# Expert loop: half of the channels of the gathered rows turned by VectorE in 32x32 blocks

## The diff under test

PE makes four transposes of each step in place of eight, for channels 0 to 511, into one bank, and ScalarE copies it as before. Channels 512 to 1023 are turned by VectorE with 16 instructions, each of which moves four 32x32 blocks straight from the gathered rows into `xgT`. Eight of them stand ahead of `hidden` and eight behind it in VectorE's order. Each step of a round has its own `xgT` now: two of the three lie in the memory of `g.xT`, which the shared expert reads before and which the folding of results loads into afterwards, so there are waits for those. The rows of the gate and up weights are put in the order that the blocks need when the weights are laid out on the host.

```diff
--- before.py
+++ after.py
@@ -29,6 +29,8 @@
 FIRST = 0
 NLIST = 10
 TABLES = 5
+QP = P // 4
+BEFORE = 8
 
 
 class Part:
@@ -112,7 +114,7 @@
         xy = s.sb("xy", [P, 2 * STEPS, D])
         xg = [xy[:, k, :] for k in range(STEPS)]
         y = [xy[:, STEPS + k, :] for k in range(STEPS)]
-        xgT = s.sb("xgT", [P, KC, P])
+        own_xgT = s.sb("xgT", [P, KC, P])
         sil, hid, hidT = s.sb("sil", [P, DE]), s.sb("hid", [P, DE]), s.sb("hidT", [P, HC, P])
         hot = s.sb("hot", [P, NT, P], BF16)
         hot2 = [s.sb(f"hot2_{h}", [P, NT, P], BF16) for h in range(2)]
@@ -124,19 +126,20 @@
 
         pair = 2 * D
         flat_xT = g.xT[:].rearrange("p k t -> p (k t)")
+        xgT = [flat_xT[:, k * KC * P:(k + 1) * KC * P].rearrange("p (k t) -> p k t", k=KC) for k in range(STEPS - 1)] + [own_xgT[:, :, :]]
         two_rows = lambda a, q: a[:, q * pair:(q + 1) * pair].rearrange("p (r d) -> p r d", r=2)
         pieces = [two_rows(flat_xT, 0), two_rows(flat_xT, 1), two_rows(wide, 3), two_rows(weights, 0),
                   two_rows(weights, 1), two_rows(wide, 0), two_rows(wide, 1), two_rows(wide, 2),
                   two_rows(weights, 2), two_rows(weights, 3), two_rows(weights, 4), two_rows(weights, 5),
                   xy[:, 0:2, :], xy[:, 2:4, :], two_rows(weights, 6), two_rows(weights, 7)]
-        place = xgT
+        place = own_xgT
         tok = s.sb("tok", [P, 2])
         zeros = xg[0]
 
         early = xy[:, STEPS:2 * STEPS, :].rearrange("p r d -> p (r d)")
         scores, biased, rest, sel, gate, pos = [early[:, q * NT * E:(q + 1) * NT * E].rearrange("p (i e) -> p i e", i=NT) for q in range(6)]
         posT, selT, gateT = [early[0:E, 6 * NT * E + q * SEQ:6 * NT * E + (q + 1) * SEQ] for q in range(3)]
-        flat_xgT = xgT[:].rearrange("p k t -> p (k t)")
+        flat_xgT = own_xgT[:].rearrange("p k t -> p (k t)")
         rw = flat_xgT[:, 0:KC * E].rearrange("p (c e) -> p c e", c=KC)
         gleft = flat_xgT[:, KC * E:KC * E + NT * NBT].rearrange("p (i b) -> p i b", i=NT)
         rb = s.sb("rb", [P, E])
@@ -174,10 +177,10 @@
         gu_landed = [s.sem(f"gu_landed{j}") for j in range(SLOTS)]
         dn_landed = [s.sem(f"dn_landed{j}") for j in range(SLOTS)]
         hot_ready, list_done, idx_ready, listed_ready = s.sem("hot_ready"), s.sem("list_done"), s.sem("idx_ready"), s.sem("listed_ready")
-        kept, xT_done, cleared = s.sem("kept"), s.sem("xT_done"), s.sem("cleared")
+        kept, xgT_ready, cleared = s.sem("kept"), s.sem("xgT_ready"), s.sem("cleared")
+        xT_done, xT_a = s.sem("xT_done"), s.sem("xT_copied_act")
         gathered = [s.sem(f"gathered{k}") for k in range(STEPS)]
         scattered = [s.sem(f"scattered{k}") for k in range(STEPS)]
-        xT_a, xT_v = s.sem("xT_copied_act"), s.sem("xT_copied_dve")
         gu_done, silu_ready, hid_ready = s.sem("gu_done"), s.sem("silu_ready"), s.sem("hid_ready")
         hidT_done, hidT_ready, dn_done = s.sem("hidT_done"), s.sem("hidT_ready"), s.sem("dn_done")
         y_a, y_v = s.sem("y_act"), s.sem("y_dve")
@@ -277,6 +280,10 @@
             for t, last in rounds(sp):
                 b = step_no(t, 0)
                 if last:
+                    sp.wait_ge(gu_done, b + STEPS - 1)
+                    sp.sem_inc(loading, 1)
+                    sp.wait_ge(xgT_ready, b + STEPS)
+                    sp.sem_inc(loading, 1)
                     sp.wait_ge(xT_done, b + STEPS)
                     sp.sem_inc(loading, 1)
                     for k in (2, 1):
@@ -341,6 +348,7 @@
             def gather_next(t, k):
                 b = step_no(t, k)
                 pool.wait_ge(idx_ready, b + STEPS + 1)
+                pool.wait_ge(xgT_ready, b + 1)
                 pool.wait_ge(xT_done, b + 1)
                 gather(b + STEPS, k)
 
@@ -459,10 +467,9 @@
                 pe.wait_ge(gathered[k], 16 * uses(t, k) + 16)
                 if begun(b):
                     pe.wait_ge(xT_a, b)
-                    pe.wait_ge(xT_v, b)
-                for n in range(KC):
-                    mm = pe.transpose(bX[n // 4][:, (n % 4) * P:(n % 4 + 1) * P],
-                                      xg[k].rearrange("t (k c) -> t c k", c=KC)[:, n, :], c["ident"])
+                for n in range(KC // 2):
+                    mm = pe.transpose(bX[0][:, n * P:(n + 1) * P],
+                                      xg[k][:, 0:D // 2].rearrange("t (k c) -> t c k", c=KC // 2)[:, n, :], c["ident"])
                 mm.then_inc(xT_done, 1)
 
             def gate_up(t, k):
@@ -473,16 +480,16 @@
                 else:
                     pe.wait_ge(gu_landed[2], 16 * t + 16)
                     pe.wait_ge(gu_landed[3], 16 * uses(t, k) + 16)
+                pe.wait_ge(xgT_ready, b + 1)
                 pe.wait_ge(xT_a, b + 1)
-                pe.wait_ge(xT_v, b + 1)
                 if begun(b):
                     pe.wait_ge(hid_ready, b)
                 for n in range(KC):
                     if not paired(t, k):
-                        mm = pe.matmul(bG[:, :], xgT[:, n, :], wgu[j][:, :, n, :], start=(n == 0), stop=(n == KC - 1))
+                        mm = pe.matmul(bG[:, :], xgT[k][:, n, :], wgu[j][:, :, n, :], start=(n == 0), stop=(n == KC - 1))
                     else:
                         for h in range(2):
-                            mm = pe.matmul(bG[HP * h:HP * h + HP, :], xgT[:, n, HP * h:HP * h + HP], wgu[2 + h][:, :, n, :],
+                            mm = pe.matmul(bG[HP * h:HP * h + HP, :], xgT[k][:, n, HP * h:HP * h + HP], wgu[2 + h][:, :, n, :],
                                            start=(n == 0), stop=(n == KC - 1))
                 mm.then_inc(gu_done, 1)
 
@@ -693,8 +700,13 @@
                 act.activation(hidT[:].rearrange("p c t -> p (c t)"), bH[:, 0:DE], ACT.Copy).then_inc(sh_hidT_ready, 1)
 
             def copy_rows(t, k):
-                act.wait_ge(xT_done, step_no(t, k) + 1)
-                act.activation(xgT[:, 0:4, :].rearrange("p k t -> p (k t)"), bX[0][:, :], ACT.Copy).then_inc(xT_a, 1)
+                b = step_no(t, k)
+                act.wait_ge(xT_done, b + 1)
+                if begun(uses(t, k)):
+                    act.wait_ge(gu_done, b - STEPS + 1)
+                elif k < STEPS - 1:
+                    act.wait_ge(sh_gu_done, NT)
+                act.activation(xgT[k][:, 0:KC // 2, :].rearrange("p c t -> p (c t)"), bX[0][:, :], ACT.Copy).then_inc(xT_a, 1)
 
             def silu(t, k):
                 b = step_no(t, k)
@@ -837,9 +849,21 @@
                 dve.tensor_copy(rows[k][:], idx[k][:, 1:2])
                 dve.tensor_copy(sgate[k][:], listed[k][:, 2:3]).then_inc(kept, 1)
 
-            def copy_rows(t, k):
-                dve.wait_ge(xT_done, step_no(t, k) + 1)
-                dve.tensor_copy(xgT[:, 4:8, :].rearrange("p k t -> p (k t)"), bX[1][:, :]).then_inc(xT_v, 1)
+            def turn_rows(t, k, first=0, end=16):
+
+                b = step_no(t, k)
+                if first == 0:
+                    dve.wait_ge(gathered[k], 16 * uses(t, k) + 16)
+                    if begun(uses(t, k)):
+                        dve.wait_ge(gu_done, b - STEPS + 1)
+                    elif k < STEPS - 1:
+                        dve.wait_ge(sh_gu_done, NT)
+                for n in range(first, end):
+                    a, q = n // 4, n % 4
+                    last = dve.transpose(xgT[k][QP * q:QP * q + QP, KC // 2:, QP * a:QP * a + QP],
+                                         xg[k][QP * a:QP * a + QP, D // 2 + P * q:D // 2 + P * (q + 1)].rearrange("t (c j) -> t c j", j=QP))
+                if end == 16:
+                    last.then_inc(xgT_ready, 1)
 
             def hidden(t, k):
                 b = step_no(t, k)
@@ -953,15 +977,15 @@
             take_list(0, 1)
             one_hot(0, 2)
             shared_hidden(3)
-            copy_rows(-1, 2)
+            turn_rows(-1, 2)
             shared_sum(2)
             shared_sum(3)
             hidden(-1, 2)
-            copy_rows(0, 0)
+            turn_rows(0, 0)
             keep(0, 0)
             take_list(0, 2)
             hidden(0, 0)
-            copy_rows(0, 1)
+            turn_rows(0, 1)
             one_hot(1, 0)
             scale(-1, 2)
             for t, last in rounds(dve):
@@ -970,10 +994,12 @@
                         keep(*later(t, k, 1))
                     if not last:
                         take_list(t + 1, k)
+                    if not last or k + 2 < STEPS:
+                        turn_rows(*later(t, k, 2), 0, BEFORE)
                     if not last or k + 1 < STEPS:
                         hidden(*later(t, k, 1))
                     if not last or k + 2 < STEPS:
-                        copy_rows(*later(t, k, 2))
+                        turn_rows(*later(t, k, 2), BEFORE, 16)
                     if not last:
                         one_hot(*later(t + 1, k, 1))
                     if last and k == 1:
@@ -1136,7 +1162,7 @@
 NJ = G * NS // P
 LC = P // GS
 NCH = SEQ // LC
```

(7 more changed lines are left out.)

## What the kernel has to compute

```python
def expert_rows(args):
    tok, g, e = args
    xb = x_pad[tok]
    h = jax.nn.silu(xb @ w_gate[e]) * (xb @ w_up[e])
    return (h @ w_down[e]) * g[:, None]
...
routed = jnp.zeros((n + 1, d), x.dtype).at[row_tok].add(y_rows.reshape(n_rows, d))[:n]
shared = (jax.nn.silu(xt @ s_gate) * (xt @ s_up)) @ s_down
```

## The kernel as it stood

| what | value |
|---|---|
| time, median of 3 runs | 2026.97 us (2024.21 to 2030.71) |
| time of the profiled execution: its span | 2022.2 us |
| PE matmul busy | 1949.2 us (96%) |
| VectorE busy | 748.4 us (37%) |
| ScalarE busy | 407.9 us (20%) |
| DMA over the span | 602.57 MB, mean 298 GB/s |

### Profiler output for the unedited kernel

One profiled execution on the slowest core, in us unless ns is written; L12 is line 12 of the kernel. 1 busy time (PEld: TensorE's weight loads), 2 busy tenths in 40 slices (PEclk: granted clock), 3 DMA queues, 4 the chain that ended last, 5 costly groups with the idle time before them and its releaser, 6 DMA issues. The chain is left out here.

```text
span 2022.2 us, 26516 instructions
## 1 busy us (share of the span) xinstructions
PE 1949.2 (96%) x8550; PEld 974.8 (48%) x8550; DVE 748.4 (37%) x1957; ACT 407.9 (20%) x905; POOL 393.0 (19%) x385
## 2 busy tenths in 40 slices
PE   8998999999999999998999999999999999999997
PEld 4453544444444444444447666554444444444443
DVE  4863442222222222245443775352222222222227
ACT  3113111111111111111002775021111111111111
POOL 0003001111111111100111998200111111111110
PEclk9999999999999999998999999999999999999999
DMA  7266957999999999977500000965999999999977
GB/s 245 60 135 244 364 206 310 398 414 400 414 398 383 398 398 404 403 312 318 116 35 1 1 2 23 418 240 218 389 401 407 411 412 390 401 408 417 380 317 326
DMA packets 118833, 602.57 MB, mean 298 GB/s; under 512 B 38668, under 2 KB 42764, under 8 KB 80496
## 3 DMA queue, kind: packets, MB, share of 16 engines
q1 hardware_dynamic: 91120, 535.72, 67.3%
q0 software_dynamic: 27648, 65.99, 8.3%
HBM read 544.08 MB, written 92.27 MB: 315 GB/s over the span
## 5 line engine op out<-in xcount | busy, mean ns | idle before, releaser
L482 PE MATMUL moe_bank<-moe_weights,moe_xgT 128*128 128x512 f32 x1024 | 462.1, 605 | 16.8 <-DMA moe_weights<-in_ex_weights 16.4
L482 PEld LDWEIGHTS moe_bank<-moe_weights,moe_xgT 128*128 128x128 f32 x1024 | 191.7, 192 | 236.9 <-issue 219.2
L849 DVE TENSOR_TENSOR moe_hid<-moe_sil,moe_bank 128x256 f32<-128x256 f32 x98 | 41.3, 421 | 664.7 <-ACT moe_sil L704 664.7
L352 POOL DMA_INDIRECT y<-moe_xy,moe_rows x94 | 95.0, 1011 | 922.5 <-DVE moe_idx L829 539.4
L515 PE MATMUL moe_bank<-moe_weights,moe_hidT 128*128 128x512 f32 x512 | 230.5, 593 | 0.0
L485 PE MATMUL moe_bank<-moe_weights,moe_xgT 128*64 128x512 f32 x512 | 226.6, 595 | 0.0
L485 PE MATMUL moe_bank<-wide,moe_xgT 128*64 128x512 f32 x512 | 226.6, 595 | 0.0
L704 ACT ACTIVATE moe_sil<-moe_bank 128x256 f32<-128x256 f32 x98 | 37.7, 384 | 663.7 <-PE moe_bank L482 462.4
L857 DVE TENSOR_SCALAR moe_xy<-moe_bank,moe_sgate 128x512 f32<-128x512 f32 x98 | 73.6, 751 | 208.0 <-PE moe_bank L515 138.5
L337 POOL DMA_INDIRECT moe_xy<-h,moe_idx x98 | 100.2, 1022 | 251.6 <-issue 197.3
L515 PEld LDWEIGHTS moe_bank<-moe_weights,moe_hidT 128*128 128x128 f32 x512 | 92.5, 191 | 93.4 <-issue 93.4
(11 more groups left out here) (406 smaller groups left out, 2474.3 us busy)
## 6 DMA issues: line engine op xcount, KB each, us to landing
moe_weights<-in_ex_weights SPq DMA_DIRECT2D x96, 2048.0 KB, 19.6
moe_weights<-in_ex_weights SPq DMA_DIRECT2D x96, 1024.0 KB, 18.2
wide<-in_ex_weights SPq DMA_DIRECT2D x34, 2048.0 KB, 23.3
wide<-in_ex_weights SPq DMA_DIRECT2D x34, 1024.0 KB, 15.2
y<-moe_xy SPq DMA_DIRECT2D x8, 4096.0 KB, 28.2
moe_weights<-y SPq DMA_DIRECT2D x16, 1024.0 KB, 19.3
wide<-y SPq DMA_DIRECT2D x8, 1024.0 KB, 14.2
odd_win<-in_od_w_in_heads SPq DMA_DIRECT2D x1, 4288.0 KB, 20.4
```

What stands on the lines that cost most here:

```text
L352: pool.indirect_dma_start(out=y_dram[:, :], out_offset=IndirectOffsetOnAxis(ap=rows[k][:, 0:1], axis=0), in_=y[k], in_offset=None, bounds_ ...
L482: mm = pe.matmul(bG[:, :], xgT[:, n, :], wgu[j][:, :, n, :], start=(n == 0), stop=(n == KC - 1))
```

## On the chip

New time over old: 1.021, so slower.

The kernel with the change takes 2069.94 us (median of 4 runs, 2066.04 to 2072.82) against 2028.84 us (4 runs) for the kernel before: a ratio of 1.021, 95% interval 1.0187 to 1.0234. It is slower by 2.1%. The profiled executions have spans of 2070.0 and 2022.2 us.

The account below looks back on a forecast made before the run. The prediction took a busy PE and nearly full DMA engines to bound the expert loop together; 2027 us, less 11 gained from PE's transposes, plus 14 lost in the prologues, gave 2030 us, range 2004 to 2052.

Parts of the forecast that it names:

- PE's saving: Expert loop: half of PE's transposes removed, 1.6 us a round; full DMA queues let through 8 us, plus 3 at the ends.
- The cost of one turn: VectorE, per 128-column instruction: about 285 ns, near 200 where neighbours overlap; sixteen take 3.3 to 4.5 us a step.
- In the loop this fits ... I expect the queue of PE to cover it.: Expert loop: VectorE grows from 9.0 to some 20 of 35.5 us; late gathers can delay PE, but its queue covers it.
- The loss in the prologues: Each layer's prologue: two blocks of turns precede the shared sum and gather list, about 7 us a layer, 14 both.
- The strongest case for a faster kernel: Loop transfers keep up, saving 1 us a round; prologue hides half its turns: 24 us gain, 2003 us; chance of faster 0.34.

## Looking back

### Why the prediction was wrong

The main cause of the measured 41 us: VectorE's turns (the 16 instructions a step that turn half of the channels) stand in its fixed order ahead of what PE waits for next. With the turns of the prologue moved to where VectorE was idle the kernel took 2047.3 us, with the one-hot mask (which PE's list matmuls read) put ahead of the second eight turns in the loop 2055.9 us, and with both 2031.4 us, against 2069.9 us as made and 2028.6 us before: 38.5 of 41 us are the order, with the same work done.

- **PE's saving is worth little, because the DMA engines are already full.** I had read DMA shares of 0.98 to 1.00 beside a PE that was busy throughout, and counted a gain of 8 us for the loops and 3 at the ends. Even that was too much: with both orders mended, letting PE make all eight transposes again changed 2031.4 us to 2031.7. With VectorE's turns replaced by plain copies in the second layer as well, undisturbed rounds fell from 35.5 to 34.3 us (1.2 us, where I had counted 1.6 us of PE's time), but six of the 15 rounds took 36.8 to 40.5 us, where in the kernel before three took 36.9 to 39.4, and all 15 took 542.2 us against 543.8. The chain of a long round runs through a load of weights of 23.09 us. With the turns in place, part of the saving went to another wait: the chain ran through a gather of 15 us and the sixteen turns behind it. Whether fewer bytes or one more slot of weights would let the saving through was not run.
- **The cost of one turn.** I estimated 285 ns for one instruction, or 200 where neighbours overlap, and 3.3 to 4.5 us for the sixteen of a step. Measured: 303 ns each, no overlap, 5.04 us. The term was a little small.
- **"In the loop this fits ... I expect the queue of PE to cover it."** This is the step that failed: the text saw that turns would stand ahead of the hidden product and of the mask, and put the cost at nothing. VectorE's share in a round, 9.0 us growing to 21.6 of 37.1, does fit; what does not is the time between the hidden product and the list matmuls. In the kernel as changed, gate_up, silu, hidden product, eight turns, mask and list matmuls form a ring of 12.2 us a step, and a round of three steps takes 37.2 us where PE alone needs 34.3 (an undisturbed round with copies in place of the turns). I compared sums of busy time and did not follow one step through VectorE's order. It cost 20.3 us in the two loops, where I had counted a gain; with the mask alone put first, 17.7 of them went.
- **The loss in the prologues.** The mechanism was named rightly (turns stand ahead of the shared sum and of the list for a gather), but sized at 7 us a layer for two blocks of turns: 14.1 and 12.3 us were measured (1.5 of the 14.1 in an output projection that the change leaves as it was, at a granted clock of 0.97 against 1.00). Three blocks of 5.04 us held PE up in layer 2, by 3.2 us at the shared sum (1.2 before), 4.25 us at the first step's gate_up and 2.5 us at a mask; and the gate_up behind the 4.25 us took 9.96 us instead of 7.1, at a mean granted clock of 0.71: 2.9 us that no queue shows.
- **The strongest case for a faster kernel** was that the transfers keep up with a faster PE. With copies in place of the turns they did for three rounds of 34.3 us, and then did not.

The sum was 2027 - 11 + 14 = 2030. With what the traces show, the span is 2022.2 + 20.3 (loops) + 26.4 (prologues) + 1.1 (elsewhere) = 2070.0 us. The range ended at 2052 because the risk in the loop, which the text named, was given no price.

### What to carry to other kernels

When work moves to an engine that is idle 60% of the time, its busy sum says little: follow one step of the loop through that engine's order, and ask what each waiting engine needs next and how much now stands in front of it; a block of 2.5 us ahead of a 0.7 us mask cost 18 us here. Before taking work from the busiest engine, look at the DMA share of the same rounds: if it is near 1.00 too, expect the saving to come back as waits for weights, as here. A block that itself waits for a transfer should not stand ahead of short work that is already due.

### What the runs showed of the hardware

- A turn of four 32x32 float32 blocks by VectorE takes 303 ns, and neighbours do not overlap: sixteen take 5.04 us, 315 ns from start to start, while small operations of VectorE in the same trace start 60 to 80 ns apart though each is 140 ns long. The Trainium skill, page "VectorE: DVE Perf Modes", section "The three transpose paths", gives 311 ns for 128x128 in bf16 in 32x32 blocks; here one instruction with the same 128 columns on 32 partitions, in float32, is as long (303 ns), so four of them, one for each quarter of the 128 partitions, take 1.26 us (4 times 315 ns).
- Waits of PE can cost more than their length. After 4.25 us of idle time gate_up took 9.96 us at a mean granted clock of 0.71; behind waits of 0.57, 1.35 and 0.27 us, one soon after the other, it took 10.09 us at 0.70; undisturbed it takes 7.1. Not every wait did this: behind a single one of 0.55 us it took 7.11 us. The Trainium skill, page "TensorE: Matmul & The Clock Gate", section "Part 1: The HAM clock gate (the "warmup" mystery)", says that the clock is let through at 1.2 or 2.4 GHz by how busy PE has lately been; the granted clocks of 0.71 and 0.70 behind the waits, mixes of these two levels, agree.
- Matmuls that start right at the end of what they waited for lose the overlap with their neighbours: the list matmuls, which multiply the one-hot mask, went from 27.3 to 65.7 us of busy time with the same count, and back to 27.9 with the mask made earlier. The mask is what PE loads as weights for them: its four loads began 0.12 us ahead of the first matmul (508.61 and 508.73) in the kernel before, and with it (1523.23 and 1523.24) in the changed one. Of such a delay, the trace books only the smaller part (14.5 us) as waiting; the other 38.4 us stand as busy time.
